# Cross attention's queries by Strassen's scheme, with two key blocks ahead of them and six behind

## What was changed

Two neighbouring column blocks of `w_xq` and the two token halves (640 tokens each) form a product of 2 x 2 blocks, with the channels halved as well. Each is computed by seven products instead of eight, over 320 tokens at a time (eight groups of seven products with four matmuls each), in the order of the gate projection. GpSimd forms the four sums of weights for each pair of blocks, VectorE sixteen sums of token blocks (128x640 each). ScalarE keeps three partial results of each group, and VectorE adds them to the banks. Two key blocks now run ahead of the queries, the first beside the norms of the last two tiles and the second beside the sums of the token blocks; the other six run behind the queries, with their own loads, and the loads of the values' weights move behind the queries. Loops over blocks are written out.

```diff
-        XQW, XKW = [at(160 + 8 * b, KD, P) for b in range(2)], [at(164 + 8 * b, KD, P) for b in range(2)]
+        XKW = [at(kb, KD, P) for kb in (160, 56, 168, 172, 168, 172, 168, 172)]
+        XQW = [(at(o, KD, P), at(o + 4, KD, P)) for o in (168, 182)]
+        XQS = [(at(o, 4, P), at(o + 2, 4, P), XQW[b][1][:, 0:4, :], at(o2, 4, P)) for b, o, o2 in ((0, 176, 180), (1, 190, 114))]
+        QD1, QD4 = at(194, 4, HT2), at(104, 4, HT2)
+        QD2, QD3 = [at(kb, HT2) for kb in (160, 162.5, 165, 117.5)], U2T[:, 0:4, HT2:T]
+        QKEPT = [at(56 + 1.25 * i, GN) for i in range(3)]
...
+        QGROUPS = KD
+        GATES_MM, GATES_EACH, LOADS_MERGE = 7 * GATES, 3 * GATES, 64 * (KD // 2)
+        def query_done(g, which):
+            return GATES_MM + seven_done(g, which, QGROUPS)
+        def key_bank(B):
+            return (4, 5, 6, 7)[B] if B < 2 else 6 + B % 2
...
-            def xq_load(B, b):
-                sp.dma_start(XQW[b], blocked(a["w_xq"][0], B * P, P)).then_inc(sem[f"xb_in_{b}"], 16)
-                sp.dma_start(XKW[b], blocked(a["w_xkv"][0], B * P, P)).then_inc(sem[f"xb_in_{b}"], 16)
+            def xk_load(B):
+                sp.dma_start(XKW[B], blocked(a["w_xkv"][0], B * P, P)).then_inc(sem[f"xb_in_{B % 2}"], 16)
+            def xq_load(i):
+                for row in range(2):
+                    sp.dma_start(XQW[i % 2][row], blocked(a["w_xq"][0], (2 * i + row) * P, P)).then_inc(sem[f"mg_in_{i % 2}"], 16)
 
             sp.wait_ge(sem["xn_ready"], N_MEM + 4)
-            xq_load(0, 0)
-            xq_load(1, 1)
+            xk_load(0)
+            xk_load(1)
+            xq_load(0)
             sp.wait_ge(sem["wo_mm"], 7 * PAIRS)
             sp.wait_ge(sem["x1_ready"], 4 * PAIRS)
+            xq_load(1)
+            for i in range(2, KD // 2):
+                sp.wait_ge(sem["gate_mm"], query_done(2 * i - 3, G3))
+                xq_load(i)
+            sp.wait_ge(sem["gate_mm"], query_done(QGROUPS - 3, G3))
+            xk_load(2)
+            xk_load(3)
+            sp.wait_ge(sem["gate_mm"], query_done(QGROUPS - 1, G3))
             sp.dma_start(WXV[0], blocked(a["w_xkv"][0], D, 512)).then_inc(sem["wxv_in_0"], 16)
-            with sp.Fori(1, KD // 2) as c:
-                for b in range(2):
-                    sp.wait_ge(sem["xb_mm"], c * 8 + (4 * b - 4))
-                    xq_load(c * 2 + b, b)
-            sp.wait_ge(sem["xb_mm"], 4 * KD)
+            for B in range(4, KD):
+                sp.wait_ge(sem["xb_mm"], B - 1)
+                xk_load(B)
+            sp.dma_start(WXV[1], blocked(a["w_xkv"][0], D + 512, 512)).then_inc(sem["wxv_in_1"], 16)
             sp.dma_start(WXO[0], blocked(a["w_xo"][0], 0, 512)).then_inc(sem["wx_in_0"], 16)
...
+            pool.wait_ge(sem["wo_mm"], 7 * PAIRS)
+            for i in range(KD // 2):
+                ga, gb = XQW[i % 2]
+                s1, s2, s3, s4 = XQS[i % 2]
+                pool.wait_ge(sem[f"mg_in_{i % 2}"], LOADS_MERGE + 32 * (i // 2 + 1))
+                half_sum(mixes, s1, gb[:, 0:4, :], gb[:, 4:KD, :], ALU.add)
+                mixes.wait()
+                half_sum(mixes, s2, s1, ga[:, 0:4, :], ALU.subtract)
+                half_sum(mixes, s3, ga[:, 0:4, :], gb[:, 0:4, :], ALU.subtract)
+                mixes.wait()
+                half_sum(mixes, s4, ga[:, 4:KD, :], s2, ALU.subtract)
...
-            def cross_project(B, b, first):
-                wait(f"xb_in_{b}", (B - b) * 16 + 32)
-                if not first:
-                    wait("q_ready", B * 3 - 3)
+            QUERY_SUMS = 4 * KD + 4 + 4 * PAIRS
+            def keys_product(B):
+                wait(f"xb_in_{B % 2}", 16 * (B // 2 + 1))
+                if B == 0:
+                    wait("ut_ready", 2 * (N_MEM + 4))
+                if B >= 4:
                     wait("xk_ready", B - 1)
-                for n, (c0, cn) in enumerate(CHUNKS):
-                    if first and b == 0:
-                        wait("x1_ready", (x1_done(PAIRS - 1, C22), x1_done(PAIRS - 1, C21), x1_done(PAIRS - 1, C12))[n])
-                        wait("ut_ready", 2 * (n_x((3, 7, 9)[n]) + 1))
-                    product(PS[:, cross_bank(b, n), 0:cn], [(XQW[b][:, k, :], U2T[:, k, c0:c0 + cn]) for k in range(KD)]
-                            ).then_inc(sem["xb_mm"], 1)
-                    if first and b == 0 and n < 2:
-                        turn_rows(n_x(NTP + n))
-                product(PS[:, 4 * b + 3, :], [(XKW[b][:, k, :], MEMT[:, k, :]) for k in range(KD)]).then_inc(sem["xb_mm"], 1)
-            cross_project(0, 0, True)
-            cross_project(1, 1, True)
-            with pe.Fori(1, KD // 2) as c:
-                for b in range(2):
-                    cross_project(c * 2 + b, b, False)
-            wait("q_ready", 3 * KD - 3)
-            wait("xk_ready", KD - 1)
+                product(PS[:, key_bank(B), :], [(XKW[B][:, k, :], MEMT[:, k, :]) for k in range(KD)]).then_inc(sem["xb_mm"], 1)
+            def query_product(g, which):
+                i, n = g // 2, g % 2
+                ga, gb = XQW[i % 2]
+                s1, s2, s3, s4 = XQS[i % 2]
+                t1, t2 = gate_cols(n)
+                half = slice(GN * n, GN * (n + 1))
+                l, bank = {G1: (ga[:, 0:4, :], 0), G2: (ga[:, 4:KD, :], 1), G3: (s4, 2), G4: (gb[:, 4:KD, :], 0),
+                           G5: (s1, 2), G6: (s2, 0), G7: (s3, 0)}[which]
+                r = {G1: lambda k: U2T[:, k, t1], G2: lambda k: U2T[:, 4 + k, t1], G3: lambda k: U2T[:, 4 + k, t2],
+                     G4: lambda k: QD4[:, k, half], G5: lambda k: QD1[:, k, half], G6: lambda k: QD2[k][:, half],
+                     G7: lambda k: QD3[:, k, half]}[which]
+                if which == G1:
+                    if g == 0:
+                        wait("x1_ready", 4 * PAIRS)
+                        wait("ut_ready", 2 * (n_x(NT - 1) + 1))
+                    if g == 1:
+                        wait("xk_ready", 2)
+                    if n == 0:
+                        wait(f"mg_in_{i % 2}", LOADS_MERGE + 32 * (i // 2 + 1))
+                    if g >= 2:
+                        wait("q_ready", g - 1)
+                if which == G2 and g >= 2:
+                    wait("gate_sum", GATES_EACH + 3 * (g - 2) + 1)
+                if which == G5 and g >= 2:
+                    wait("gate_sum", GATES_EACH + 3 * (g - 2) + 3)
+                if which == G6:
+                    wait("pool_sums", QUERY_SUMS + 4 * (i + 1))
+                    wait("gate_kept", GATES_EACH + 3 * g + 1)
+                    if g == 0:
+                        wait("act_sums", 24)
+                if which == G7:
+                    wait("gate_kept", GATES_EACH + 3 * g + 2)
+                    if g == 0:
+                        wait("act_sums", 28)
+                if which == G4:
+                    wait("gate_kept", GATES_EACH + 3 * g + 3)
+                    if g == 0:
+                        wait("act_sums", 32)
+                if which == G3:
+                    wait("gate_sum", GATES_EACH + 3 * g + 2)
+                for k in range(4):
+                    last = pe.matmul(PS[:, 3 * (g % 2) + bank, 0:GN], l[:, k, :], r(k), start=(k == 0 and which in (G1, G2, G5)),
+                                     stop=(k == 3), skip_group_check=which in (G3, G4, G6, G7))
+                last.then_inc(sem["gate_mm"], 1)
+            keys_product(0)
+            for t in range(NTP, NT):
+                turn_rows(n_x(t))
+            keys_product(1)
+            for g in range(QGROUPS):
+                query_product(g, G1)
+                if g:
+                    query_product(g - 1, G4)
+                    query_product(g - 1, G3)
+                query_product(g, G2)
+                query_product(g, G6)
+                query_product(g, G5)
+                query_product(g, G7)
+            query_product(QGROUPS - 1, G4)
+            query_product(QGROUPS - 1, G3)
+            for B in range(2, KD):
+                keys_product(B)
+            wait("q_ready", QGROUPS)
+            wait("gate_sum", GATES_EACH + 3 * QGROUPS)
...
-            def queries_out(B, b):
-                for n, (c0, cn) in enumerate(CHUNKS):
-                    act.wait_ge(sem["xb_mm"], B * 4 + (n + 1))
-                    act.copy(QX[:, bass.ds(B, 1), c0:c0 + cn].rearrange("p a n -> p (a n)"), PS[:, cross_bank(b, n), 0:cn]).then_inc(sem["q_ready"], 1)
-            queries_out(0, 0)
-            queries_out(1, 1)
-            with act.Fori(1, KD // 2) as c:
-                for b in range(2):
-                    queries_out(c * 2 + b, b)
+            def query_kept(g, n, which):
+                act.wait_ge(sem["gate_mm"], query_done(g, which))
+                if g:
+                    act.wait_ge(sem["gate_sum"], GATES_EACH + 3 * (g - 1) + (1, 3, 2)[n])
+                act.copy(QKEPT[n], PS[:, 3 * (g % 2), 0:GN]).then_inc(sem["gate_kept"], 1)
+            def query_21(g):
+                t1, t2 = gate_cols(g % 2)
```

(88 more changed lines are left out.)

## The computation

```python
def cross_attention(h, mem, wq, wkv, wo):
    B, L, _ = h.shape
    M = mem.shape[1]
    q = (h @ wq).reshape(B, L, X_HEADS, X_HEAD_DIM)
    kv = (mem @ wkv).reshape(B, M, 2, X_HEADS, X_HEAD_DIM)
    s = jnp.einsum('bqhd,bkhd->bhqk', q, kv[:, :, 0]).astype(F32) * (X_HEAD_DIM ** -0.5)
    ...
x = x + cross_attention(rmsnorm(x, P['norm_x'][l]), rmsnorm(mem, P['norm_mem'][l]),
                        P['w_xq'][l], P['w_xkv'][l], P['w_xo'][l])
```

## Baseline

| | |
|---|---|
| median of 3 runs | 2747.7 us (2744.48 to 2748.73) |
| the profiled execution | 2748.03 us, span 2746.2 us |
| TensorE matmul (PE) busy | 2640.7 us, 96% of the span |
| VectorE (DVE) busy | 879.5 us, 32% |
| ScalarE (ACT) busy | 417.7 us, 15% |
| GpSimd (POOL) busy | 252.5 us, 9% |
| chain that ended last | PE 89%, DVE 8%, ACT 1%, issue 1% |
| mean granted TensorE clock | 0.982 of full speed |

### One profiled run, no edit

How to read it: one execution, slowest core, us unless ns; L and a number is a source line. 1 busy time by engine, 2 the same in 40 slices (tenths; PEclk the granted TensorE clock), 3 DMA queues, 4 the chain that set the end, 5 groups by cost and what they waited for, 6 DMA issues and landing times.

```text
span 2746.2 us, 29716 instructions
## 1 busy us (share of the span) xinstructions
PE 2640.7 (96%) x12283; PEld 1779.1 (65%) x12283; DVE 879.5 (32%) x1526; ACT 417.7 (15%) x946; POOL 252.5 (9%) x270
## 2 busy tenths in 40 slices
PE   7999899999989999999999999977999999999997
PEld 4554454466567777764455476547788788778876
DVE  5566723166773121134300044362111111111112
ACT  3120000144451101102100022110000000000002
POOL 0120100000001001042000002000110010011001
PEclk9999999999999999999999999978999999999999
DMA  4110211000001010041011100136787778778776
GB/s 156 31 50 11 80 54 31 0 1 16 1 24 47 24 46 24 24 168 31 31 46 46 61 31 24 69 123 250 245 270 256 263 256 281 252 244 271 255 263 245
DMA packets 189938, 315.78 MB, mean 115 GB/s; under 512 B 6122, under 2 KB 69951, under 8 KB 189216
## 3 DMA queue, kind: packets, MB, share of 16 engines
q1 hardware_dynamic: 181952, 292.87, 30.8%
q0 software_dynamic: 7904, 21.76, 3.1%
HBM read 288.40 MB, written 26.21 MB: 115 GB/s over the span
## 4 chain that ended last, share of the span: by engine, by line
PE 89%; DVE 8%; ACT 1%; issue 1%; DMA 0%; POOL 0%; POOLq 0%; DVEq 0%; SPq 0%; ACTq 0%
PE banks L748 60%; PE banks L1030 9%; PE banks L929 5%; PE banks L1119 4%; PE banks L1244 3%; PE banks L949 2%; PE banks L1378 2%; DVE arena L1895 2%; PE banks L964 1%; PE banks L764 1%; PE banks L1348 1%; DVE arena L1752 1%; DVE arena L2279 0%; DVE arena L2282 0%; DVE arena L2395 0%
## 5 line engine op out<-in xcount | busy, mean ns | idle before, releaser
L748 PE MATMUL banks<-arena 128*128 128x160 f32 (+3 forms) x8070 | 1754.3, 379 | 24.8 <-ACT arena L1449 7.9
L748 PEld LDWEIGHTS banks<-arena 128*128 128x128 f32 x8070 | 1247.0, 191 | 538.7 <-issue 480.3
L1030 PE MATMUL banks<-arena 128*128 128x320 f32 x896 | 243.5, 433 | 2.6 <-DVE arena L2031 2.1
L634 POOL TENSOR_TENSOR arena<-arena 128x512 f32<-128x512 f32 (+1 forms) x72 | 109.5, 1533 | 1303.7 <-DMA arena<-in_w_br_hyena 759.0
L1030 PEld LDWEIGHTS banks<-arena 128*128 128x128 f32 x896 | 169.8, 190 | 72.4 <-issue 2.3
L2360 DVE TENSOR_TENSOR arena<-arena,banks 128x160 f32<-128x160 f32 x128 | 41.2, 321 | 521.6 <-ACT arena L1679 489.2
L1679 ACT ACTIVATE arena<-banks 128x160 f32<-128x160 f32 x120 | 36.4, 304 | 764.4 <-PE banks L748 764.4
L929 PE MATMUL banks<-arena 128*128 128x512 f32 (+1 forms) x384 | 144.7, 527 | 2.5 <-DVE arena L1935 2.5
L1119 PE MATMUL banks<-arena 128*128 128x512 f32 x280 | 122.6, 593 | 0.7 <-ACT arena L1589 0.7
L1995 DVE TENSOR_REDUCE att<-banks 128x1 f32<-128x1024 f32 (+1 forms) x80 | 81.4, 1059 | 129.8 <-PE banks L949 129.7
L929 PEld LDWEIGHTS banks<-arena 128*128 128x128 f32 x384 | 71.4, 193 | 56.6 <-issue 53.7
(11 more groups left out here) (237 smaller groups left out, 1591.6 us busy)
## 6 DMA issues: line engine op xcount, KB each, us to landing
arena<-in_w_exp_gate SPq DMA_DIRECT2D x32, 2048.0 KB, 8.0
arena<-in_w_exp_up SPq DMA_DIRECT2D x32, 2048.0 KB, 12.9
arena<-in_w_exp_down SPq DMA_DIRECT2D x32, 2048.0 KB, 17.8
arena<-in_w_in SPq DMA_DIRECT2D x36, 512.0 KB, 4.1
arena<-in_x_prompt SPq DMA_DIRECT2D x8, 1024.0 KB, 8.0
residual_rows<-arena SPq DMA_DIRECT2D x10, 512.0 KB, 2.6
normed_rows<-arena SPq DMA_DIRECT2D x10, 512.0 KB, 2.6
arena<-residual_rows SPq DMA_DIRECT2D x5, 1024.0 KB, 14.7
```

The lines of the kernel that those rows point to most:

```text
L634: done.inc(pool.tensor_tensor(out, l, r, op))
L748: last = pe.matmul(out, l, r, start=(n == 0), stop=(n == len(pairs) - 1))
L1030: last = pe.matmul(PS[:, 3 * (g % 2) + bank, 0:GN], l[:, k, :], r[:, k, :], start=(k == 0 and which in (G1, G2, G5)), stop=(k == 3), skip_ ...
```

## Forecast, written ahead of the run

TensorE was taken to bound the changed stretch. From 2747.7 us, 16.8 us saved by the products less about 0.5 to 1.5 us gave 2731.7 us; predicted 2731.5 us, range 2728.5 to 2736, chance of faster 0.93.

## On the chip

Run time went down by 0.71%.

The changed kernel took 2724.82 us, median of 4 runs (2722.1 to 2731.34), against 2747.78 us before (4 runs, 2744.48 to 2748.73). The ratio is 0.9929, with a 95% interval from 0.9909 to 0.995: 13.7 to 25 us faster. The profiled execution took 2731.34 us, with a span of 2729.3 us at a mean granted clock of 0.982.

The account below looks back on a forecast made before the run.

Parts of the forecast that it names:

- 16.8 us by the products: Query stage on TensorE: seven half-size products for eight, as in the gate stage, take 120.6 us instead of 137.4 us.
- 0.5 to 1.5 us at the ends: Stretch from first key block through the memory's values: net loss taken off the 16.8 us saved, about 0.5 to 1.5 us.
- the base of the sum: Whole kernel: 2747.7 us, the time before the change, from which 16 us were subtracted to give 2731.7 us.
- 0.6 us of cover lost: Before the queries: the last tile's transposes lose some 0.6 us of cover.
- 0.43 us at the end: End of the last query group: one wait such as the gate stage's, 0.43 us.
- 0 to 2 us for loads: Later key blocks: the fifth block's load queues behind 2 MB that take 10.9 us, which may cost 0 to 2 us.
- the old wait of 1.30 us: TensorE's one wait on VectorE for the last tile's transposition, 1.30 us, was to move under the second key block.
- The token sums: Sixteen VectorE sums, about 0.84 us each, should just fit under the second key block's 6.87 us and products needing none.

## Looking back

### Why the prediction was wrong in its time and right in its mechanism

**The main cause of the gain is the seven products.** From the end of the output projection to the end of the values' first part (the stretch), the profiled time fell from 250.40 to 233.73 us, by 16.67 us; predicted was 16.8 us by the products, less 0.5 to 1.5 us at the ends, so 15.3 to 16.3 us. With the eight plain products put back in the new order, loads and loops, the stretch took 249.85 us and the kernel 2743.4 us, no different from before (ratio 1.0006, 0.9995 to 1.0016). So 16.1 of the 16.67 us are arithmetic, its wait at the end included, and 0.55 us come from order, loads and loops, which had no term in the sum.

**The step that failed is the base of the sum.** The forecast took 16 us from a median of 2747.7 us, as if that were the kernel's time, and gave a range of 7.5 us; what the clock does from run to run had no term. But the kernel before alone spans 9.4 us: 23 more runs gave 2738.76 to 2748.17 us, median 2741.66 us, eleven at a mean granted clock of 0.983 and twelve at 0.985 to 0.987, and their means lie 6 us apart (2745.9 and 2739.9 us). The runs that the forecast started from (2744.48 to 2748.73 us) lie where the group at 0.983 lies. Three of the first four runs of the changed kernel had 0.985, and the medians differed by 23 us. Run again beside those 23, the changed kernel took 2725.8 us and the kernel before 2741.66 us: 15.9 us apart, ratio 0.9937 (0.9924 to 0.995). From a base of 2741.66 us the same 16 us would have given 2725.7 us. So the base lay some 6 us above the median of these 23 runs, and the 16 us agree with the 15.9 us measured (13.7 to 20.8 us by the interval). That they agree to 0.1 us is luck, as the median of the kernel before depends on how many of its runs fall into each group. A range from 2728.5 to 2736 us had no room for what both kernels do from run to run.

**Where that scatter lies** can be seen in the traces, cut at the two ends of the stretch (us; the rest is the span less the two others):

| profiled run | clock | start of the stretch | stretch | rest |
|---|---|---|---|---|
| before | 0.982 | 1344.77 | 250.40 | 1151.0 |
| changed | 0.982 | 1340.74 | 233.73 | 1154.8 |
| changed, run again | 0.985 | 1339.22 | 233.73 | 1151.2 |
| eight products, new order | 0.987 | 1335.53 | 249.85 | 1148.0 |
| no key blocks ahead | 0.980 | 1347.62 | 246.13 | 1152.6 |

The start moves by 12 us between kernels whose work up to there is the same. Between the kernel before and the changed kernel run again the spans differ by 22.1 us: 16.67 us are in the stretch, 5.55 us lie ahead of it, and the rest is the same. Two windows of that earlier part, of the kernel before (window, length, busy us of PE, PEld, DVE, ACT and POOL, granted clock, DMA share, GB/s):

```profile
400.00:440.00 40.00, 35.02 (x101) 19.12 (x100) 16.11 (x27) 1.54 (x3) 0.00 (x0) 0.91 0.35 105
520.00:560.00 40.00, 35.52 (x118) 17.04 (x117) 13.15 (x17) 10.96 (x20) 0.00 (x0) 0.91 0.00 0
```

and of the changed kernel when it was run again:

```profile
400.00:440.00 40.00, 35.02 (x110) 19.49 (x109) 16.86 (x28) 0.84 (x3) 0.00 (x0) 1.00 0.34 103
520.00:560.00 40.00, 35.52 (x142) 17.79 (x140) 18.08 (x25) 14.29 (x27) 0.00 (x0) 1.00 0.00 1
```

In both windows TensorE stands still in either run for about 5 us in 40 (35.02 and 35.52 us busy), but in one run the clock fell to half for a while in each window (0.50 from 414 to 416 us, for one), in the other it did not. The first profiled run of the changed kernel shows the difference within one kernel: in the second window it had the same 35.52 us busy, but 0.91.

```profile
520.00:560.00 40.00, 35.52 (x133) 18.12 (x132) 15.68 (x21) 12.62 (x22) 0.00 (x0) 0.91 0.00 1
```

The Trainium skill, page "TensorE: Matmul & The Clock Gate", section "What's actually happening", says that the array's clock is gated by how busy the array has lately been, and that the slow part at a kernel's start differs from run to run of one kernel. The traces agree that it differs, here in mid-kernel: 0.91 and 1.00 for the same 35.52 us of busy time in two runs of the changed kernel. Why the kernel before was at 0.983 in 11 of 23 runs and the changed kernel at 0.982 in only one of ten is open, and so is whether the change has a part in it: the median's extra 6 us are placed by this, not fully explained.

**The small terms** of the sum, 0.6 us of cover lost, 0.43 us at the end and 0 to 2 us for loads, less the old wait of 1.30 us, come to -0.3 to 1.7 us, not quite to the 0.5 to 1.5 us that were taken off. The token sums were predicted to just fit under the second key block and the products that need none, and they did: TensorE waited for no sum, though a sum took 0.91 us in the mean instead of 0.84 us. The 0 to 2 us for key loads behind the 2 MB of the values' weights did not come: a key block landed in 4.0 us under a product of 6.87 us. The 0.6 us of cover that the last tile's transposes would lose, a figure that no row shows, were not lost either: up to the first query product the stretch spends 16.21 - 13.74 = 2.47 us beyond its two key blocks, and the kernel before spent 16.52 - 13.74 = 2.78 us beyond its first two chunks. One wait of 0.4 us for the transposes is left on TensorE's path, so the old one did not go under the second key block entirely. The one wait at the end of the last group was 0.43 us, as taken from the gate stage.

**The blocks ahead are what lets the gain through.** With all key blocks behind the queries the kernel took 2740.85 us, 15 us more than the changed kernel and no faster than before (ratio 0.9995, 0.9984 to 1.0006). In the trace 12.4 us of this lie in the stretch; where the rest lies is not shown. TensorE waited 8.7 us for norms and sums, where the changed kernel waits 0.4 us, and its own work took some 4 us longer, most of it at half clock. By an estimate from the chain of waits the clock counts for about 1.1 us of the 12.4 us, and about 3.6 us are VectorE's work that took longer beside the sums of GpSimd.

### What to carry to other kernels

Seven products for eight are worth nearly their eighth of TensorE's time, here 16.1 of 137.4 us, and a stage that already runs the same form without waits gives the price. But the norms and sums in front need other ready work over them, or the stall and what it brings take most of it back, here 12.4 of 16.67 us in the traced stretch. Price a stretch from its own rows, and take the base and the width of the range from the spread of the runs and their granted clocks, not from one median.

### What the runs showed of the hardware that was not expected

GpSimd's sums lengthen VectorE's work beside them. The scaling of a normed row took 0.75 us before, and 0.75 us with the eight plain products in the new order, where GpSimd has no sums to form (timelines of VectorE, first of the kernel before, then with eight products: start us, us, what):

```profile
1348.04 0.75 DVE L1745 TENSOR_SCALAR arena<-arena,stat 128x1024 f32<-128x1024 f32 x1
```

```profile
1338.80 0.75 DVE L1828 TENSOR_SCALAR arena<-arena,stat 128x1024 f32<-128x1024 f32 x1
```

but 1.71 and 1.49 us in the changed kernel, while GpSimd worked for 6.01 us from 1340.83 us:

```profile
1344.01 1.71 DVE L1838 TENSOR_SCALAR arena<-arena,stat 128x1024 f32<-128x1024 f32 x1
...
1345.90 1.49 DVE L1838 TENSOR_SCALAR arena<-arena,stat 128x1024 f32<-128x1024 f32 x1
```

The Trainium skill, page "SBUF — State Buffer", section "SBUF: two separate sides", says that for some instructions VectorE needs a pair of ports that it shares with GpSimd, and that whichever starts first holds it for its whole instruction while the other is blocked; the trace agrees, with an addition of 0.7 to 1 us, no more than one GpSimd sum (6.01 us for four). Under the first key block this cost nothing. With all key blocks behind the queries, the two scalings stood on the chain with 1.70 and 1.50 us, and so did two token sums that took 1.78 us beside GpSimd, where the others took 0.84 us.

The slow clock behind a stall need not count in full. With all key blocks behind the queries, TensorE's clock was at 1.00 until 1350 us, fell while TensorE stood still for 5.0 us, and was at 0.50 from 1352 to 1360 us. TensorE's work there took about 4 us longer than at full clock, but only about 1.1 us of it, an estimate from the transposes on the chain (1.95 us for 0.87 us), delayed anything: the rest ran beside token sums that TensorE had to wait for anyway.
